# Packed weight units, split seams and a one-part scatter matrix in a two-layer MoE trunk kernel

**Trace summary.** How to read it: one execution, slowest core, us unless ns; L and a number is a source line. 1 busy time by engine, 2 the same in 40 slices (tenths; PEclk the granted TensorE clock), 3 DMA queues, 4 the chain that set the end, 5 groups by cost and what they waited for, 6 DMA issues and landing times.

```text
span 1656.6 us, 22661 instructions
## 1 busy us (share of the span) xinstructions
PE 1614.6 (97%) x7565; PEld 1335.8 (81%) x7565; DVE 1265.9 (76%) x1240; ACT 1059.9 (64%) x1102; POOL 34.7 (2%) x58
## 2 busy tenths in 40 slices
PE   7999999999999999999999999999999999999997
PEld 6878878887887887888888888888888888888885
DVE  5555764555564486888888898988988888888886
ACT  5565654343556645776776776776776776776775
POOL 0000000000000004200000000000000000000000
PEclk9999999999999998999999999999999999999999
DMA  9533455555453353999999999999999999999993
GB/s 342 181 140 123 145 191 183 198 177 194 161 174 131 115 178 107 354 367 352 349 367 342 349 367 341 351 367 340 351 367 341 349 367 342 352 367 341 343 366 137
DMA packets 331401, 455.99 MB, mean 275 GB/s; under 512 B 15152, under 2 KB 267312, under 8 KB 331360
## 3 DMA queue, kind: packets, MB, share of 16 engines
q1 hardware_dynamic: 330720, 453.14, 80.1%
q0 software_dynamic: 640, 2.30, 0.4%
HBM read 454.34 MB, written 1.05 MB: 275 GB/s over the span
## 4 chain that ended last, share of the span: by engine, by line
PE 92%; DVE 3%; ACT 3%; issue 1%; DMA 0%; DVEq 0%; SPq 0%; ACTq 0%
PE bank L510 28%; PE bank L512 28%; PE bank L511 28%; PE bank L708 2%; PE bank L611 1%; PE bank L795 1%; PE bank L794 1%; ACT w_hi L866 1%; PE bank L589 1%; PE bank L540 1%; DVE w_lo L1154 1%; DVE work L1176 0%; PE bank L559 0%; DVE xs L1262 0%; PE bank L599 0%
## 5 line engine op out<-in xcount | busy, mean ns | idle before, releaser
L1154 DVE TENSOR_TENSOR w_lo<-raw_ring,w_hi 128x2048 fp32r<-128x2048 f32 x429 | 982.5, 2292 | 268.5 <-ACT w_hi L866 259.8
L866 ACT CAST w_hi<-raw_ring 128x2048 fp32r<-128x2048 f32 x429 | 819.6, 1912 | 155.4 <-PE bank L512 153.7
L510 PE MATMUL bank<-w_hi,xg_hi 128*128 128x512 f32 x896 | 360.7, 403 | 0.0
L512 PE MATMUL bank<-w_hi,xg_lo 128*128 128x512 f32 x896 | 351.6, 392 | 0.0
L511 PE MATMUL bank<-w_lo,xg_hi 128*128 128x512 f32 x896 | 350.0, 391 | 0.0
L510 PE MATMUL bank<-w_hi,t_hi 128*128 128x512 f32 x656 | 263.6, 402 | 1.7 <-DVE gates L1258 1.4
L511 PE MATMUL bank<-w_lo,t_hi 128*128 128x512 f32 x656 | 256.4, 391 | 0.0
L512 PE MATMUL bank<-w_hi,t_lo 128*128 128x512 f32 x656 | 256.4, 391 | 0.0
L510 PE MATMUL bank<-w_hi,aT_hi 128*128 128x512 f32 x536 | 210.0, 392 | 2.3 <-DVE aT_lo L1320 2.3
L512 PE MATMUL bank<-w_hi,aT_lo 128*128 128x512 f32 x536 | 208.8, 390 | 0.0
L511 PE MATMUL bank<-w_lo,aT_hi 128*128 128x512 f32 x536 | 208.6, 389 | 0.0
(11 more groups left out here) (165 smaller groups left out, 1024.1 us busy)
## 6 DMA issues: line engine op xcount, KB each, us to landing
raw_ring<-in_w_moe_gate SPq DMA_DIRECT2D x224, 512.0 KB, 5.3
raw_ring<-in_w_moe_up SPq DMA_DIRECT2D x224, 512.0 KB, 6.5
raw_ring<-in_w_moe_down SPq DMA_DIRECT2D x224, 512.0 KB, 5.9
raw_ring<-in_w_in SPq DMA_DIRECT2D x88, 512.0 KB, 4.5
raw_ring<-in_w_ff_gate SPq DMA_DIRECT2D x22, 512.0 KB, 3.7
raw_ring<-in_w_ff_up SPq DMA_DIRECT2D x22, 512.0 KB, 4.7
raw_ring<-in_w_ff_down SPq DMA_DIRECT2D x22, 512.0 KB, 3.9
raw_ring<-in_w_br SPq DMA_DIRECT2D x16, 512.0 KB, 4.3
```

The costliest lines, as they stand in the source:

```text
L510: pe.matmul(to, l_hi, r_hi, start=first, stop=False)
L512: return pe.matmul(to, l_lo, r_hi, start=False, stop=last)
L866: act.copy(w_hi[:, u % SPLIT, :], raw_ring[:, u % RAW, :]).then_inc(s_hi, 1)
L1154: dve.tensor_tensor(w_lo[:, s, :], raw_ring[:, u % RAW, :], w_hi[:, s, :].bitcast(F32), ALU.subtract).then_inc(s_lo, 1)
```

**Old kernel.**

| what | value |
|---|---|
| median of three runs | 1656.74 us (1655.71 to 1658.39) |
| the profiled execution's own time | 1658.48 us |
| its span | 1656.6 us |
| TensorE matmuls busy | 1614.6 us (97%) |
| VectorE busy | 1265.9 us (76%) |
| ScalarE busy | 1059.9 us (64%) |
| HBM read | 454.34 MB, 275 GB/s over the span |

**Task.**

```python
for layer in range(2):
    h = rms_norm(x, norm_mix[layer])
    proj = h @ w_in[layer]                 # q, k, v of three mixers, and three gates
    y_a, y_b, y_c = ...                    # three attentions, each times its w_br
    merged = g_a * y_a + g_b * y_b + g_c * y_c
    x = x + merged @ w_out[layer]
    h = rms_norm(x, norm_ffn[layer])
    if layer == 0:
        x = x + (silu(h @ w_gate) * (h @ w_up)) @ w_down
    else:
        top_val, top_idx = top_k(h @ w_router, 2)
        combine = sum(one_hot(top_idx, 8) * softmax(top_val)[..., None], axis=-2)
        for e in range(8):                 # d_ff 3584 for each expert
            x = x + combine[:, e:e+1] * (silu(h @ wg[e]) * (h @ wu[e])) @ wd[e]
return rms_norm(x, norm_final)
```

**Modification.**

- The host lays out every weight unit as one contiguous block, so that a unit is one transfer of 1 MB instead of two of 512 KB. The order in which units come is the same.
- The gains of the first three norms are applied at the rounding and the split (a gain for each partition of the transposed stream), so `xs` itself is transposed and `times_gain` is left only for the router's norm and the last one. `gain` of norm 0 is no longer broadcast to all partitions at the start; a table of 128 x 24 floats is loaded behind `ident`.
- The transposes of a seam are put inside the last product before it (first half) and the first product behind it (second half). In the dense layer's last two groups the activations' transposes are put inside the `down` before.
- The scatter matrix holds zeros and ones in one part, `back`. Its row sum gives each slot's weight, `slot_w`, which scales the expert's output where that is rounded and split. The combine has two passes instead of three.
- The rotary table holds cos once.

```diff
-        back_hi = sb("back_hi", [P, T], F32R)
-        back_lo = sb("back_lo", [P, T], F32R)
+        back = sb("back", [P, T], F32R)
+        slot_w = sb("slot_w", [P, 1])
...
             load_x(0)
-            sp.dma_start(gain, row(norm_mix[0], D)).then_inc(s_gain0, 16)
             sp.dma_start(ident[:], c_ident).then_inc(s_ident, 16)
-            def fill(u, turn_value, parts):
+            sp.dma_start(gain_col[:], gains_T).then_inc(s_gain0, 16)
+            def fill(u, turn_value, src):
                 slot = u % RAW
-                for k, (to, src) in enumerate(parts(raw_ring[:, slot, :])):
-                    if k == 0 and turn_value is not None:
-                        sp.wait_ge(s_lo, turn_value)
-                    sp.dma_start(to, src).then_inc(s_raw[slot], 16)
-            def square(w, kh, cg):
-                def parts(dst):
-                    v = dst.rearrange("p (k c) -> p k c", k=4)
-                    rows = w.rearrange("(k p) c -> p k c", p=P)
-                    return [(v[:, q:q + 2, :], rows[:, 4 * kh + q:4 * kh + q + 2, cg * COL:(cg + 1) * COL]) for q in (0, 2)]
-                return parts
...
-            def gate_up(wg, wu, kh, g):
-                def parts(dst):
-                    v = dst.rearrange("p (k s c) -> p k s c", k=4, s=2)
-                    return [(v[:, :, s, :], w.rearrange("(k p) c -> p k c", p=P)[:, 4 * kh:4 * kh + 4, bass.ds(g * FG, FG)])
-                            for s, w in enumerate((wg, wu))]
-                return parts
...
+                if turn_value is not None:
+                    sp.wait_ge(s_lo, turn_value)
+                sp.dma_start(raw_ring[:, slot, :], src).then_inc(s_raw[slot], 16)
...
+            for u in range(MOE_U0):
+                if u == 4:
+                    for to, src in ((rope[:], c_rope), (mask[:], c_masks),
+                                    (sinks[:].rearrange("p l h -> p (l h)"),
+                                     row(attn_sinks.rearrange("l h -> (l h)"), DEPTH * HEADS["A"])),
+                                    (router[:], w_router[0].rearrange("(k p) e -> p k e", p=P))):
+                        sp.dma_start(to, src).then_inc(s_const, 16)
+                fill(u, u - RAW + 1 if u >= RAW else None, w_dense[u])
+                if u == 0:
+                    load_x(1)
...
             def item_stream(i, e):
-                wg, wu, wd = w_moe_gate[0, e], w_moe_up[0, e], w_moe_down[0, e]
-                def at(j, parts):
-                    fill(MOE_U0 + j, moe_unit(i, j - RAW + 1), parts)
-                at(0, gate_up(wg, wu, 0, 0))
...
+                with sp.Fori(0, ITEM_UNITS // RAW) as turn:
+                    for q in range(RAW):
+                        fill(MOE_U0 + q, turn * RAW + moe_unit(i, q - RAW + 1), w_moe[e, turn * RAW + q])
...
-            def transpose_stream(n, halves=(0, 1)):
-                for half in halves:
-                    if n == 3 and half:
-                        keep_warm(WARM_HALF, bank[4], warm)
-                    pe.wait_ge(s_xg, 4 * n + 2 * half + 2)
-                    transpose_act(norm_call(n), half, h_tok)
-                pe.wait_ge(s_trl, 4 * norm_call(n) + 2)
+            def transpose_stream(n, half):
+                if n == 0:
+                    pe.wait_ge(s_x[half], 16)
+                elif n < 3:
+                    pe.wait_ge(s_xs, xs_before(n) - 2 + 2 * half)
+                else:
+                    pe.wait_ge(s_xg, 2 * half + 2)
+                transpose_act(norm_call(n), half, xs if n < 3 else h_tok)
...
-                for ch in range(2):
-                    square(u + U_OUT + 2 + ch, 1, out_bank[ch])
-            def gate_up(u, kh, par, tbs, l_hi, l_lo, ready):
+                square(u + U_OUT + 2, 1, out_bank[0])
+                def next_stream(t, k):
+                    if (t, k) == (0, 4):
+                        transpose_stream(2 * l + 1, 0)
+                square(u + U_OUT + 3, 1, out_bank[1], next_stream)
...
+            def early_transpose(ch, t):
+                if (ch, t) == (1, 0):
+                    act_transpose(even, TB, DENSE_G)
+            def early_stream(ch, t):
+                if (ch, t) == (1, 1):
+                    transpose_stream(2, 0)
+            gate_up(n, 0, even, TB, t_hi, t_lo, n + 1)
+            act_transpose(odd, TB, DENSE_G - 1)
+            gate_up(n + 1, 1, even, TB, t_hi, t_lo, n + 2)
+            down(n + 2, odd, TB, acc2, DENSE_G - 1, n + 3, False, False, between=early_transpose)
+            n += 3
+            down(n, even, TB, acc2, DENSE_G, n + 1, False, True, halves=True, between=early_stream)
...
-                        product(bank[4 + 2 * ch + t][:], back_hi[:, t * P:(t + 1) * P], back_lo[:, t * P:(t + 1) * P],
-                                y_hi[:, ch * COL:(ch + 1) * COL], y_lo[:, ch * COL:(ch + 1) * COL],
-                                True, True).then_inc(s_cmb, 1)
+                        to, rows = bank[4 + 2 * ch + t][:], back[:, t * P:(t + 1) * P]
+                        pe.matmul(to, rows, y_hi[:, ch * COL:(ch + 1) * COL], start=True, stop=False)
+                        pe.matmul(to, rows, y_lo[:, ch * COL:(ch + 1) * COL], start=False, stop=True).then_inc(s_cmb, 1)
...
+            def round_stream(n, half):
+                if n == 0 and half == 0:
+                    act.wait_ge(s_gain0, 16)
+                call = norm_call(n)
+                for b in (2 * half, 2 * half + 1):
+                    act.wait_ge(s_tr, 4 * call + b + 1)
+                    for k in range(2):
+                        kt = 2 * b + k
+                        last = act.activation(t_hi[:, kt, :], tr_bank(call, b)[:, k * T:(k + 1) * T], ACT.Copy,
+                                              scale=gain_col[:, n, kt:kt + 1])
+                    last.then_inc(s_trh, 1)
...
-                act.copy(back_hi[:], bank[4][:, 0:T]).then_inc(s_bkh, 1)
+                act.activation(flat[:, 8 * FG:9 * FG], bank[4][:, 0:T], ACT.Copy, accum_out=slot_w[:]).then_inc(s_bkh, 1)
...
-                    act.copy(y_hi[:, ch * COL:(ch + 1) * COL], bank[2 + ch][:]).then_inc(s_yh, 1)
+                    act.activation(y_hi[:, ch * COL:(ch + 1) * COL], bank[2 + ch][:], ACT.Copy,
+                                   scale=slot_w[:]).then_inc(s_yh, 1)
...
-            def split_before_transposed(u, call, half):
-                if half:
-                    split_transposed(call, 0)
-                static(u)
-                if half:
-                    split_transposed(call, 1)
+            def split_stream(n, half):
+                call = norm_call(n)
+                for b in (2 * half, 2 * half + 1):
+                    dve.wait_ge(s_trh, 4 * call + b + 1)
+                    for k in range(2):
+                        kt = 2 * b + k
+                        last = dve.scalar_tensor_tensor(out=t_lo[:, kt, :], in0=tr_bank(call, b)[:, k * T:(k + 1) * T],
+                                                        scalar=gain_col[:, n, kt:kt + 1], in1=t_hi[:, kt, :].bitcast(F32),
+                                                        op0=ALU.mult, op1=ALU.subtract)
+                    last.then_inc(s_trl, 1)
...
-            times_gain(0, 0)
-            split_transposed(0, 0)
+            dve.wait_ge(s_gain0, 16)
+            split_stream(0, 0)
             static(0)
-            times_gain(0, 1)
             static(1)
-            split_transposed(0, 1)
+            split_stream(0, 1)
...
-                dve.tensor_tensor(back_lo[:], bank[4][:, 0:T], back_hi[:].bitcast(F32), ALU.subtract).then_inc(s_bkl, 1)
+                dve.tensor_scalar(back[:], bank[4][:, 0:T], 0.0, None, ALU.is_gt).then_inc(s_bkl, 1)
...
-                    dve.tensor_tensor(y_lo[:, a], bank[2 + ch][:], y_hi[:, a].bitcast(F32), ALU.subtract).then_inc(s_yl, 1)
+                    dve.scalar_tensor_tensor(out=y_lo[:, a], in0=bank[2 + ch][:], scalar=slot_w[:], in1=y_hi[:, a].bitcast(F32),
+                                             op0=ALU.mult, op1=ALU.subtract).then_inc(s_yl, 1)
...
+def _gate_up(wg, wu, kh, g):
+    pair = [w.reshape(KT, P, -1)[4 * kh:4 * kh + 4, :, g * FG:(g + 1) * FG] for w in (wg, wu)]
+    return np.stack(pair, axis=2).transpose(1, 0, 2, 3).reshape(P, UNIT)
+def _down(wd, g):
+    return wd[g * FG:(g + 1) * FG].reshape(2, P, D).transpose(1, 0, 2).reshape(P, UNIT)
```

More of the change, by code:

```diff
@@ L136, in raw_turn, with bass_trunk @@
     return u // RAW + 1
-def bass_trunk(nc, x, norm_mix, w_in, attn_sinks, w_br, w_out, norm_ffn, w_ff_gate, w_ff_up, w_ff_down,
-               w_router, w_moe_gate, w_moe_up, w_moe_down, norm_final, c_ident, c_masks, c_rope, c_route, out):
+def bass_trunk(nc, x, attn_sinks, w_dense, w_router, w_moe, gains_T, gain_ffn, gain_final, c_ident, c_masks, c_rope, c_route, out):
     ctx = ExitStack()
@@ L210, in bass_trunk @@
         mask = sb("mask", [P, 3, T])
-        rope = sb("rope", [P, TB, 2, DH])
+        rope = sb("rope", [P, TB, 3 * DH // 2])
         sinks = sb("sinks", [P, DEPTH, HEADS["A"]])
```

(200 more changed lines are left out.)

**Effect.** The kernel now needs 0.57% less time.

The changed kernel takes 1647.42 us, the median of five runs (1644.57 to 1648.97); the kernel before takes 1656.74 us beside it. The ratio is 0.9943, with a 95% interval of 0.9927 to 0.9959, so it is faster by about 9 us (7 to 12). The forecast was 1638 us, with a range of 1630 to 1645.

What follows compares the result with a forecast made beforehand. The prediction took TensorE to bound the kernel almost everywhere (1614.6 us busy of 1656.6). Its terms summed as 12.5 + 2 + 3 + 1.5 = 19 us saved, hence 1638 us, range 1630 to 1645.

Steps and rivals of the forecast that it cites:

- the combine's third pass: Expert combine: dropping the pass with the scatter matrix's low part, 32 matmuls of 390 ns on the path, saves 12.5 us.
- 2 at the start: Kernel start: the gain's broadcast and 1.30 us of gain multiplication leave the path before the first transpose, saving 2 us.
- 3 at the seam near 412 us: Dense layer to second mixer: splitting the seam, with gain multiplication off the chain, gives back about 3 us.
- 1.5 at the other two: The two other seams: splitting them gives back about 1.5 us together.
- the way to the other side: Expert stage: VectorE can't follow a faster combine, the 12.5 us become waits and seams stall: 1657 us; no chance given.
- next to nothing: Expert output: the new scaling rides on roundings and splits already there, so it costs next to nothing.
- the low clock there: Near 412 us: granted clock of 0.66 in the second window costs up to another 1.7 us.
- packed transfers would give nothing: Weight transfers: packed units lengthen transfers in each row, but TensorE hardly waits for a weight, so nothing is gained.

**Why the prediction was wrong.**

It forecast 1638 us as 1656.7 less 19: 12.5 us from the combine's third pass, 2 at the start, 3 at the seam near 412 us, 1.5 at the other two. Measured were 1647.4 us.

**The combine's term failed: 12.5 us was the wrong price.** That is the main cause of the miss. The row of the third pass says 32 matmuls, 12.5 us, mean 390 ns, and the forecast took this as time that leaves the path. But a row's mean is the time from the start of one matmul to its own end, and neighbours overlap: in the timeline they begin 0.227 us apart, at the full clock level. With two more such passes in each combine an expert took 1.81 us longer (126.59 in place of 124.78), 0.226 us for each of eight passes. 32 passes are therefore worth 7.3 us and not 12.5, which is 5.2 of the 9.4 us that the forecast missed by. The rows of the kernel before show it without a timeline: the three groups of `xg` alone, 896 matmuls each, are listed with 1062 us (360.7 + 351.6 + 350.0), though all of them lie between 647.6 and 1635.4 us, with everything else of the experts between them. The Trainium skill, "TensorE: Matmul & The Clock Gate", states both sides of this. Under "Single matmul latency" it gives (398 + N)/2.4 ns for a bf16 matmul by itself, by which an estimate for N = 512 is 379 ns. In its description of the phases (the part on NX overlap) it says that the drain of one matmul overlaps the fill of the next, and gives a gap of about 216 ns between back-to-back matmuls of N = 512. The trace agrees in kind, with 390 and 227 ns for fp32r.

**VectorE took back part of what was left.** The forecast named a VectorE that can't follow a faster combine as the way to the other side; it happened in small. It also took the new scaling of the expert's output to cost next to nothing. A shorter combine brings TensorE 0.91 us earlier to the next `down`, which needs `aT_lo`. VectorE makes that behind weight splits and four additions of the expert's output, in one stretch without a gap, and had 0.97 us to spare before. That margin had to pay for a delay of the scaling too: the output's rounding with a weight for each partition took 1.27 us for the two halves on ScalarE in place of 1.08, and the next `w_hi`, with which VectorE's stretch begins, came 0.2 us later behind the gather. (The output's split on VectorE took 1.41 us in place of 1.29, but VectorE then still waited 0.97 us for that `w_hi`, so this was not what delayed it.) Counted from the gather, `aT_lo` is ready at 19.48 us in place of 19.31. So "next to nothing" was 0.17 us on a chain that had become critical. Of the 0.97 us some 0.13 are the way from VectorE's end to TensorE's start, as the changed kernel shows; 0.91 + 0.17 - 0.84 leaves 0.24 us, and the first pitch is 0.22 us too long, the next one 0.10. These are 0.32 of the 0.43 us that are missing; of the rest, 0.07 us are also missing in the kernel without the wait, and were not traced. An expert's period fell from 124.78 to 124.30 us, not to 123.87. The scatter change by itself, on the kernel before, gave 124.30 us as well, and 3 us in the time (1 to 5). With the activations' split put between the two halves of the addition, so that `aT_lo` is ready 1.11 us before the `down`, the two pitches were 0.23 us again and the period 123.94 us. Over seven periods the chain costs 2.5 us.

**The start and the seams came out about right in sum, but in part by luck.** The first product starts 1.7 us earlier, and 1.3 us of that is left after the first unit (forecast: 2). The seam near 412 us gave 2.4 us (forecast: 3), but about half of this is no work of the change. The forecast counted the low clock there (0.66 over 5 us) as something that the old seam costs. Two kernels with that same seam, the one with the new scatter matrix alone and the one with extra passes, had the full clock there and came through it 1.2 and 1.3 us faster than the kernel before. So some 1.2 us are what the clock happened to do in the kernel before's trace, and some 1.2 us are the gain multiplication gone from the chain. The seam to the dense layer gave 2.5 us, more than was set down for it and the router's seam together (1.5). At the router's seam and the routing behind it the lead grew by 0.4 us in the changed kernel, but fell by 1.2 and 1.1 us in the two other kernels that have the changed seams (one with the old scatter matrix, one with the activations' split moved); why was not traced. Not foreseen were 1.5 us in the dense layer's last two groups, where the activations' transposes now come inside the `down` before (the kernel before waited 1.40 us for `aT_lo` at 407 us). With the old scatter matrix in it, the changed kernel took 1649.1 us, 7.7 us under the kernel before, where start and seams were put at 6.5.

**That packed transfers would give nothing fits the traces.** The lead stays the same between the seams, while the transfers are packed throughout, and with packed transfers and the old scatter matrix an expert took 124.78 us, as in the kernel before. Packing alone was not run, so its share at the start and at the seams is open.

**One loss in the traces is no cost of the change.** The changed kernel's trace falls 2 us behind in the attention of layer 0. TensorE has waited there for the copies of keys, and in most traces the granted clock is then low for some time. The windows of the kernel before, of the changed kernel, of the scatter change by itself, and of the changed kernel with the activations' split moved forward:

```profile
98.00:108.00 10.00, 7.33 (x40) 6.39 (x41) 4.35 (x19) 7.46 (x20) 0.00 (x0) 1.00 0.32 111
```

```profile
98.00:108.00 10.00, 8.64 (x33) 7.36 (x33) 4.45 (x19) 6.61 (x17) 0.00 (x0) 0.66 0.27 105
```

```profile
98.00:108.00 10.00, 7.68 (x33) 6.44 (x34) 4.45 (x19) 7.46 (x21) 0.00 (x0) 0.83 0.39 119
```

```profile
98.00:108.00 10.00, 8.76 (x49) 7.64 (x50) 4.35 (x19) 7.54 (x20) 0.00 (x0) 1.00 0.32 105
```

The kernel with only the scatter change, whose attention is that of before, loses 0.9 us at the same place. The last one, whose attention is that of the changed kernel, loses nothing. In layer 1 it is the other way: the kernel before has a low stretch there (0.91 over 20 us) and the changed one has none. Where such a stretch falls differs from trace to trace, and one of them moves a time by one or two microseconds.

With the combine at 7.3 - 2.5 us the forecast's sum would be 11.3 us, and the time 1645.4. What is left, 2 us, is within the spread of the runs of either kernel. In fourteen runs of the kernel before the times go from 1653.3 us, at a mean granted clock of 0.995, to 1660.3 us at 0.990. It was not traced further.

**What to carry to other kernels.**

A matmul that stands in a stream costs the distance between two starts, not the mean length in its row: here 227 against 390 ns. Read the pitch from the timeline, or divide the length of a stretch that TensorE fills by its count, before you price a pass. When TensorE is made faster at one place, look for the next operand it will ask for, and subtract what the engine behind that operand has to spare there; the mean load of that engine doesn't tell, and its order of work may be cheaper to change than the work itself.

**What the runs showed of the hardware.**

- 128x512 matmuls on fp32r, each with its own 128x128 weight load and listed as 390 ns long, start 227 ns apart at the full clock level, whether they are the products or the combine's passes.
- A copy of 128x512 from PSUM on ScalarE that takes a scale for each partition took 0.685 us (0.590 without it), and VectorE's subtraction with such a scalar 0.746 us (0.686 without it):

```profile
L1058 ACT ACTIVATE aT_hi<-bank,slot_w x16: 679/685/690, 764.9 to 1632.9; 128x512 fp32r<-128x512 f32 x16
L1458 DVE SCALAR_TENSOR_TENSOR aT_lo<-bank,slot_w,aT_hi x16: 741/746/752, 765.6 to 1633.7; 128x512 fp32r<-128x512 f32 x16
```

- ScalarE's row sum for `slot_w` adds an instruction of its own, listed with 0.19 us behind the copy of 0.37 us.
- Behind TensorE's waits in the attention the granted clock fell in each of the six traces, but not at the same layer in each. Over 98 to 108 us (layer 0) it was 1.00 in the kernel before and 0.66 in the changed one, over 495 to 515 us (layer 1) 0.91 and 1.00. With the scatter change alone it was 0.83 and 0.91.
- The same seam with the same waits of TensorE (0.26 and 1.43 us) was followed by a stretch at a low clock in one trace (0.88 over 14 us) and by none in two others (1.00), a difference of 1.2 to 1.3 us.
